# Sums of squares for the q/k norms as token columns on TensorE, and an earlier turn for the decay rows

## The diff under test

The sums of squares of q and k (8 heads' worth) are no longer made as 8 rows of 512 tokens, with 8 matmuls of 512 columns against a selecting column, but as token columns: for each of the 8 tiles and each of the 4 groups of 128 tokens one matmul with the squares as its stationary side and one column of ones as its moving side. Root and reciprocal then work on 128 x 32 elements instead of 8 x 512, and four transposes (lR) bring the result back to rows behind mq 0. The decay rows (gR) are transposed ahead of lz 3 instead of behind it; the totals they come from are taken by VectorE after its third scan instead of its second. The order of the jobs, and of the work on ScalarE and VectorE, follows: ScalarE copies the high part of the decay rows between two Silu, and takes the root behind the exponentials of the decays.

```diff
--- before.py
+++ after.py
@@ -139,8 +139,8 @@
         jobs += [("lx", l, j) for j in range(4)] + [("gc", l, j) for j in range(4)]
         jobs += [("lg", l, j, gate) for j in range(4) for gate in range(2)]
         jobs += [("gc", l, j) for j in range(4, 8)] + [("gba", l), ("gc", l, 8), ("gc", l, 9), ("gT", l)]
-        jobs += [("gc", l, 10), ("gc", l, 11), ("lz", l, 0), ("lz", l, 1), ("gC", l), ("lz", l, 2), ("lz", l, 3), ("gR", l), ("l2", l)]
-        jobs += [("gB", l, h, 1) for h in range(H)] + [("mq", l, 0), ("mq", l, 1)]
+        jobs += [("gc", l, 10), ("gc", l, 11), ("lz", l, 0), ("lz", l, 1), ("gC", l), ("lz", l, 2), ("gR", l), ("lz", l, 3)]
+        jobs += [("gB", l, h, 1) for h in range(H)] + [("l2", l), ("mq", l, 0), ("lR", l), ("mq", l, 1)]
         jobs += [("lb", l, j) for j in range(8)] + [("mq", l, 2)]
         jobs += [("gB", l, h, 0) for h in range(H)] + [("mkv", l, j) for j in range(3)]
         jobs += [(g, l, tt) for g in ("kk", "qk") for tt in range(NT)]
@@ -247,7 +247,7 @@
         colA = sb("colA", [P, DEPTH, NCOL_A])
         colB = sb("colB", [P, DEPTH, NCOL_B])
         ones = sb("ones", [P, P])
-        onecol = sb("onecol", [P, 4 * H])
+        onecol = sb("onecol", [P, 2 * H])
         rs = sb("rs", [P, S])
         tmp = sb("tmp", [P, 2, S])
         small = sb("small", [P, 64])
@@ -350,7 +350,7 @@
         g_x, g_y, g_s, g_s2, g_acc, g_neg, g_rest, g_exp = (
             arena[:, rb["kbe"] + S + 16 * n:rb["kbe"] + S + 16 * n + 16] for n in range(8))
         g_scale = arena[:, rb["kbe"] + S + 128:rb["kbe"] + S + 128 + H]
-        l2row = rs[0:2 * H, :]
+        l2col = arena[:, rb["kbe"] + S + 160:rb["kbe"] + S + 192]
 
         qr = view(rb, "v", 4, S)
         qn, kn = view({"qn": rb["lt"]}, "qn", MH, S), view({"kn": rb["XT"]}, "kn", MH, S)
@@ -875,7 +875,7 @@
                     ps = take(*job)
                     for n, src in enumerate(srcs):
                         pe.wait_ge(*after(*waits[n]))
-                        ins = mm(ps[0:H, 0:S], onecol[:, 2 * H - 1 - n:3 * H - 1 - n], src, start=n == 0, stop=n == H - 1)
+                        ins = mm(ps[0:H, 0:S], onecol[:, H - 1 - n:2 * H - 1 - n], src, start=n == 0, stop=n == H - 1)
                     ins.then_inc(filled(*job), 1)
 
                 split_pair(("lx", l, 0), ("lx", l, 1), ph)
@@ -919,21 +919,25 @@
                         ins = nc.tensor.transpose(ps[0:2 * H, tt * P:(tt + 1) * P], src(tt), ident)
                     ins.then_inc(filled(*job), 1)
 
-                tile("lz", 3)
                 pe.wait_ge(*after("decays", l))
                 to_rows(("gR", l), lambda tt: gN[:, 16 * tt:16 * tt + 2 * H])
-                ps = take("l2", l)
-                for n in range(2 * H):
-                    pe.wait_ge(*after("l2_sq", l, n))
-                    ins = mm(ps[0:2 * H, 0:S], onecol[:, 2 * H - 1 - n:4 * H - 1 - n], l2sq[:, n, :], start=n == 0, stop=n == 2 * H - 1)
-                ins.then_inc(filled("l2", l), 1)
+                tile("lz", 3)
                 if l == 0:
                     pe.wait_ge(*after("sel"))
                 for h in range(H):
                     ps = take("gB", l, h, 1)
                     pe.wait_ge(*after("gc_rows", l))
                     broadcast(ps, H + h, 1).then_inc(filled("gB", l, h, 1), 1)
+                ps = take("l2", l)
+                for n in range(8):
+                    pe.wait_ge(*after("l2_sq", l, n))
+                    for tt in range(NT):
+                        ins = mm(ps[:, 8 * tt + n:8 * tt + n + 1], l2sq[:, n, tt * P:(tt + 1) * P], ones[:, 0:1],
+                                 start=n == 0 and tt == 0, stop=n == 7 and tt == NT - 1)
+                ins.then_inc(filled("l2", l), 1)
                 tile("mq", 0)
+                pe.wait_ge(*after("l2_inv", l))
+                to_rows(("lR", l), lambda tt: l2col[:, 8 * tt:8 * tt + 8])
                 tile("mq", 1)
                 for j in range(8):
                     ps = take("lb", l, j)
@@ -1487,6 +1491,11 @@
                     act.wait_ge(*after("lv", l, j))
                     a(lbb[:, j, :], lbb[:, j, :], ACT.Sqrt).then_inc(up("lsq", l, j), 1)
 
+                def rows_hi(job, n, turn):
+
+                    act.wait_ge(*full(*job))
+                    a(rows[0:2 * H, n, :].bitcast(F32R), bank(*job)[0:2 * H, 0:S], ACT.Copy).then_inc(up("row_hi", l, turn), 1)
+
                 def silu_z(j):
                     if j >= 2:
                         act.wait_ge(*after("lz_used", l, j - 2))
@@ -1502,29 +1511,28 @@
                             a(l2sq[:, q, :], gqkv(q), ACT.Square).then_inc(up("l2_sq", l, q), 1)
                     if j in (2, 9):
                         await_split("lz", l, 1 if j == 2 else 2)
+                    if j == 5:
+                        rows_hi(("gR", l), 1, 0)
                     if j in (5, 8):
                         silu_z(j // 4 - 1)
                 await_split("lz", l, 3)
                 silu_z(2)
                 silu_z(3)
-                act.wait_ge(*full("gR", l))
-                a(rows[0:2 * H, 1, :].bitcast(F32R), bank("gR", l)[0:2 * H, 0:S], ACT.Copy).then_inc(up("row_hi", l, 0), 1)
-                act.wait_ge(*full("l2", l))
-                a(l2row, bank("l2", l)[0:2 * H, 0:S], ACT.Sqrt, bias=EPS6[0:2 * H, :]).then_inc(release("l2", l), 1)
-                act.wait_ge(*read("l2", l))
-                act.sem_inc(up("l2_root", l), 1)
                 act.wait_ge(*after("decays", l))
                 link(a(th(g_exp), gcol4[:, :, 1, :], ACT.Exp))
                 a(gcol4[:, :, 3, :], th(g_rest), ACT.Exp).then_inc(up("exp_gc", l), 1)
                 for h in range(H):
                     act.wait_ge(*full("gB", l, h, 1))
                     a(qg[:, h, :], bank("gB", l, h, 1)[:, 0:S], ACT.Exp).then_inc(up("egb", l, h), 1)
-                act.wait_ge(*after("l2_inv", l))
-                a(rows[0:2 * H, 0, :].bitcast(F32R), l2row, ACT.Copy).then_inc(up("row_hi", l, 1), 1)
-                keep(("mq", l, 0), cq[:, 0, :])
                 for tt in range(NT):
                     act.wait_ge(*read("gB", l, H - 1, 1))
                     a(dtm[:, tt, :, :], dtm[:, tt, :, :], ACT.Exp).then_inc(up("dexp", l, tt), 1)
+                act.wait_ge(*full("l2", l))
+                a(l2col, bank("l2", l)[:, 0:32], ACT.Sqrt, bias=EPS6).then_inc(release("l2", l), 1)
+                act.wait_ge(*read("l2", l))
+                act.sem_inc(up("l2_root", l), 1)
+                keep(("mq", l, 0), cq[:, 0, :])
+                rows_hi(("lR", l), 0, 1)
                 keep(("mq", l, 1), cq[:, 1, :])
                 keep(("mq", l, 2), cq[:, 2, :])
                 keep(("mkv", l, 0), ckv[:, 0, :])
@@ -1660,7 +1668,7 @@
 
             link(v.memset(ones[:, :], 1.0))
             link(v.memset(onecol[:, :], 0.0))
-            link(v.memset(onecol[:, 2 * H - 1:2 * H], 1.0))
+            link(v.memset(onecol[:, H - 1:H], 1.0))
             for n, val in enumerate((1e-6, 1e-5, 0.0, 1.0, 1.0)):
                 link(v.memset(small[:, n:n + 1], val))
             v.memset(zeros, 0.0).then_inc(up("ones",), 1)
@@ -2097,29 +2105,29 @@
                     link(v.tensor_tensor(lbb[:, j, :], lbb[:, j, :], li[:, j, :], ALU.mult))
                     v.tensor_tensor_scan(oc[:, j, :], la[:, j, :], lbb[:, j, :], 0.0, ALU.mult, ALU.add).then_inc(up("lh", l, j), 1)
                     dve.wait_ge(*after("lh", l, j))
-                    if j == 1:
+                    if j == 2:
                         chunk_totals()
 
                 def pair(n, row):
 
                     link(v.tensor_copy(rows[0:H, n, :].bitcast(F32R), row))
                     return v.tensor_tensor(rows[32:32 + H, n, :].bitcast(F32R), row, rows[0:H, n, :], ALU.subtract)
+
+                def rows_lo(job, n, turn):
+
+                    dve.wait_ge(*after("row_hi", l, turn))
+                    v.tensor_tensor(rows[32:PAIR, n, :].bitcast(F32R), bank(*job)[0:2 * H, 0:S], rows[0:2 * H, n, :],
+                                    ALU.subtract).then_inc(release(*job), 1)
+                    dve.wait_ge(*read(*job))
 
                 for j in range(2):
                     dve.wait_ge(*read("lz", l, j))
                     v.tensor_tensor(oc[:, j, :], oc[:, j, :], tmp[:, j % 2, :], ALU.mult).then_inc(up("lz_used", l, j), 1)
+                rows_lo(("gR", l), 1, 0)
+                v.sem_inc(up("gc_rows", l), 1)
                 for j in range(2, 4):
                     dve.wait_ge(*read("lz", l, j))
                     v.tensor_tensor(oc[:, j, :], oc[:, j, :], tmp[:, j % 2, :], ALU.mult).then_inc(up("lz_used", l, j), 1)
-                dve.wait_ge(*after("row_hi", l, 0))
-                v.tensor_tensor(rows[32:PAIR, 1, :].bitcast(F32R), bank("gR", l)[0:2 * H, 0:S], rows[0:2 * H, 1, :],
-                                ALU.subtract).then_inc(release("gR", l), 1)
-                dve.wait_ge(*read("gR", l))
-                v.sem_inc(up("gc_rows", l), 1)
```

(8 more changed lines are left out.)

## The program it belongs to

```python
def l2norm(x):
    return x * lax.rsqrt(jnp.sum(x * x, axis=-1, keepdims=True) + L2_EPS)

# hybrid_layer
qkv = jax.nn.silu(causal_dwconv(jnp.concatenate([gq, gk, gv], axis=-1), gdn_conv_w))
q = l2norm(qkv[..., :GDN_HEADS * GDN_DK].reshape(B, S, GDN_HEADS, GDN_DK))
k = l2norm(qkv[..., GDN_HEADS * GDN_DK:2 * GDN_HEADS * GDN_DK].reshape(B, S, GDN_HEADS, GDN_DK))
beta = jax.nn.sigmoid(gb)
g = -jnp.exp(gdn_a_log) * jax.nn.softplus(ga + gdn_dt_bias)

# gated_delta_rule
gc = jnp.cumsum(g.reshape(B, N, C, H).transpose(0, 1, 3, 2), axis=-1)
decay = jnp.exp(jnp.where(tril, gc[..., :, None] - gc[..., None, :], -jnp.inf))
```

## Where the time went without the edit

| | |
|---|---|
| time, median of 3 runs | 2239.43 us (2236.85 to 2242.36) |
| the profiled execution, its own time | 2236.85 us |
| its span in the trace | 2234.8 us |
| TensorE matmuls busy | 2137.4 us, 96% of the span |
| VectorE busy | 1279.9 us, 57% |
| ScalarE busy | 893.5 us, 40% |
| GpSimd busy | 625.4 us, 28% |

### Profiler output for the unedited kernel

How to read it: one execution, slowest core, us unless ns; L and a number is a source line. 1 busy time by engine, 2 the same in 40 slices (tenths; PEclk the granted TensorE clock), 3 DMA queues, 4 the chain that set the end, 5 groups by cost and what they waited for, 6 DMA issues and landing times. The chain is left out here.

```text
span 2234.8 us, 25471 instructions
## 1 busy us (share of the span) xinstructions
PE 2137.4 (96%) x9696; PEld 1593.6 (71%) x9696; DVE 1279.9 (57%) x1988; ACT 893.5 (40%) x1406; POOL 625.4 (28%) x282
## 2 busy tenths in 40 slices
PE   8999999998999999998999999899999999989997
PEld 6777864766677864767777876677877688667776
DVE  4788845456688845456587734435155876244341
ACT  4432254433432255433473233445234633144441
POOL 2233420333323320333342300124433331001252
PEclk9999999997999999998999999999999999999999
DMA  6323321322222321322221012113232210111132
GB/s 221 103 78 104 109 66 57 125 92 85 85 92 101 118 67 48 115 88 104 78 85 57 11 41 83 38 48 108 95 123 75 69 38 20 57 38 48 57 113 85
DMA packets 48185, 180.24 MB, mean 81 GB/s; under 512 B 5728, under 2 KB 6624, under 8 KB 46658
## 3 DMA queue, kind: packets, MB, share of 16 engines
q1 hardware_dynamic: 47938, 178.49, 23.4%
q10 hardware_dynamic: 128, 0.13, 0.0%
HBM read 163.93 MB, written 14.68 MB: 80 GB/s over the span
## 5 line engine op out<-in xcount | busy, mean ns | idle before, releaser
L2383 POOL TENSOR_TENSOR w_lo<-wraw,w_hi 128x1024 fp32r<-128x1024 f32 (+1 forms) x222 | 550.6, 2482 | 1439.7 <-ACT w_hi L1150 1439.7
L1150 ACT ACTIVATE w_hi<-wraw 128x1024 fp32r<-128x1024 f32 (+1 forms) x222 | 233.7, 1053 | 692.3 <-PE bank L599 437.0
L585 PE MATMUL bank<-h_hi,w_hi 128*128 128x512 f32 (+1 forms) x1584 | 412.1, 402 | 1.1 <-ACT h_hi L1174 1.1
L594 PE MATMUL bank<-h_lo,w_hi 128*128 128x512 f32 (+1 forms) x1584 | 395.2, 392 | 0.2
L599 PE MATMUL bank<-h_hi,w_lo 128*128 128x512 f32 x1552 | 383.5, 389 | 0.0
L585 PEld LDWEIGHTS bank<-h_hi,w_hi 128*128 128x128 f32 (+1 forms) x1584 | 294.2, 189 | 95.1 <-issue 33.4
L594 PEld LDWEIGHTS bank<-h_lo,w_hi 128*128 128x128 f32 (+1 forms) x1584 | 298.3, 188 | 66.8 <-DVE h_lo L1688 1.7
L599 PEld LDWEIGHTS bank<-h_hi,w_lo 128*128 128x128 f32 x1552 | 290.1, 187 | 61.8
L702 PE MATMUL bank<-arena,wdir 128*128 128x512 f32 x256 | 114.3, 598 | 0.0
L856 PE MATMUL bank<-arena,wdir 128*128 128x512 f32 x208 | 97.6, 605 | 0.7 <-DMA wdir<-in_w_direct 0.7
L2294 DVE TENSOR_TENSOR bank<-bank,con 128x128 f32<-128x128 f32 x64 | 19.2, 299 | 132.7 <-PE bank L1068 131.6
(11 more groups left out here) (380 smaller groups left out, 3318.3 us busy)
## 6 DMA issues: line engine op xcount, KB each, us to landing
wraw<-in_w_split SPq DMA_DIRECT2D x220, 512.0 KB, 3.3
wdir<-in_w_direct SPq DMA_DIRECT2D x44, 512.0 KB, 3.3
x_park<-arena SPq DMA_DIRECT2D x3, 2048.0 KB, 6.2
arena<-x_park SPq DMA_DIRECT2D x3, 2048.0 KB, 7.9
hg_park<-arena SPq DMA_DIRECT2D x2, 2048.0 KB, 8.8
arena<-hg_park SPq DMA_DIRECT2D x2, 2048.0 KB, 8.1
arena<-bias_rows SPq DMA_DIRECT2D x2, 1792.0 KB, 7.3
arena<-in_xT SPq DMA_DIRECT2D x2, 1024.0 KB, 7.2
```

The lines of the kernel that those rows point to most:

```text
L585: mm(ps[0:wd, 0:S], hi[:, k, :].bitcast(F32R), h_hi[:, k, :].bitcast(F32R), start=k == 0 and not begun, stop=False)
L594: ins = mm(ps[0:wd, 0:S], hi[:, k, :].bitcast(F32R), h_lo[:, k, :].bitcast(F32R), start=False, stop=bool(parts) and k == KT - 1)
L1150: a(w_hi[:, n % 2, 0:f].bitcast(F32R), wraw[:, n % 2, 0:f], ACT.Copy).then_inc(hi_done, 1)
L2383: nc.gpsimd.tensor_tensor(w_lo[:, n % 2, 0:f].bitcast(F32R), wraw[:, n % 2, 0:f], w_hi[:, n % 2, 0:f], ALU.subtract).then_inc(lo_done, 1)
```

## Forecast, written ahead of the run

TensorE, 96% busy over the changed span, sets the end: 4.4 + 1.8 + 4 + 2 + 0.6 - 1.45 - 1.74 - 1.8 = +7.8 us a layer, about +15 us in all. Predicted 2253 us, range 2241 to 2261.

## On the chip

Slower: a run takes 0.84% more time than it did.

The changed kernel takes 2259.27 us (median of four runs, 2258.31 to 2259.80), the kernel before 2240.89 us beside it: a ratio of 1.0084, 95% interval 1.0065 to 1.0101, so slower by 18.4 us.

The account below looks back on a forecast made before the run.

Parts of the forecast that it names:

- The wait for the decays: Ahead of lz 3, TensorE stands about 4.4 us a layer until VectorE's third scan and two short copies end.
- the 1.8 us set down for the slow clock: In the matmuls behind the new wait for the decays, a slow TensorE clock adds 1.8 us a layer.
- The sums: Sums of squares: 64 one-column instructions replace 16 wide ones of 7.03 us; clock falls, about 11 us, +4 us a layer.
- layer 0 repeats them: All forecast figures are for layer 1; layer 0 was taken to show the same, +7.8 us a layer.
- The transposes back, and mq 0: Four more transposes add 0.6 us a layer; mq 0 behind the sums runs 2 us longer.
- The waits given back: Saved per layer: 1.45 us before the first broadcasts, 1.74 us before the last, about 1.8 us of slow clock behind that.
- the milder case: Clock holds through the one-column work; TensorE instead waits some 3 us for the new roots; total near +12 us.

## Looking back

### Why the prediction was right, and where a term was off

**The outcome.** Forecast was slower, 2253 us; the changed kernel takes 2259.27 us against 2240.89. The main cause has two parts, each undone by itself. One is that TensorE now asks for the transposed decays ahead of the gate tile lz 3, while VectorE takes their totals one scan later: it stands idle for 3.9 us a layer, and lz 3 then runs at a lower clock (0.65 and 0.58 of full speed at its start). With the totals put back behind the second scan alone the wait fell to 1.2 us a layer and the kernel took 2251.36 us, 13.1 us over the 2238.22 us of before beside it instead of 18.4. The other is that the 32 one-column matmuls a layer (64 instructions in the trace) bring TensorE's clock from 1.00 to 0.50 of full speed, so that the sums of squares take 11.4 and 13.1 us instead of 7.03. With the sums put back as 8 wide matmuls (16 instructions, 7.03 us) alone the kernel took 2248.53 us, 10.3 us over before.

**The wait for the decays: right.** The prediction took the end of VectorE's third scan plus two copies against the end of lz 2, about 4.4 us. The trace shows 3.88 us of idle time, ended by the second of the two instructions for the totals, and lz 3 took 7.26 us instead of 5.44, the 1.8 us set down for the slow clock. The wait is 0.5 us shorter than the 4.4 because the totals, which took 0.6 us between the second scan and the work for the third, no longer stand ahead of the third. Part of VectorE's time up to that scan goes into two instructions that take 2.78 and 2.72 us where others of the same shape take 0.69. They were as long in the kernel before, so the change did not bring them, and the forecast, worked out from that kernel's times, held them already:

```profile
1740.30 2.77 DVE L2097 TENSOR_TENSOR arena<-arena 128x512 f32<-128x512 f32 x1
...
1744.36 2.71 DVE L2096 TENSOR_TENSOR arena<-arena 128x512 f32<-128x512 f32 x1
```

After the change GpSimd forms a low part of the weights in SBUF at 1757.72 to 1760.47 and 1761.65 to 1764.47 us; each of the two long instructions starts within one of these times and ends 0.5 to 0.6 us behind it. The Trainium skill, "SBUF — State Buffer", section "Who interferes with whom", says that a VectorE instruction with two SBUF inputs contends with a GpSimd instruction that reads SBUF, and that the one that starts first holds the shared ports for its whole length. The trace agrees: the 0.69 us became 2.78 and 2.72. No run here took that contention away, so this cause is argued, not shown.

**The sums: right in cause, too small in one layer.** The prediction said that 64 one-column instructions save nothing at full clock, and that the clock would fall under them, to about 11 us. In layer 1 they took 11.4 us. The step that was mis-sized is "layer 0 repeats them": in layer 0 the clock fell sooner (0.68 over the first 2.1 us of the sums, against 0.94 over the first 3 us in layer 1), the sums took 13.1 us, and that layer lost 9.8 us over the stretch from lz 2 to the broadcasts behind mq 2, not 7.8; 1.7 of these 2.0 us are the sums. Why the clock fell sooner there stays open. With 128 columns of ones as the moving side, the same 64 instructions and weight loads took 7.41 us at a granted clock of 1.00, which rules out the loads as the reason; with the one-column sums alone in the order of before, behind 11 us without a wait, they still took 11.13 us, with the clock at 0.51 for the last 8.5 of them, which rules out a preceding wait. What the engine did before this fall was one-column matmuls back to back. The Trainium skill, "TensorE: Matmul & The Clock Gate", section "What's actually happening", has the clock gated by how busy TensorE has lately been, between 1.2 and 2.4 GHz, and ties the lower one to idle time. The two levels agree with the granted 0.50 and 1.00. On the cause the measurement differs and decides: the profile counts TensorE busy for 8.50 of the 8.50 us at 0.51.

**The transposes back, and mq 0: right.** Four transposes cost 0.36 us between starts (0.6 was set down), and mq 0 ran 2.3 us longer (2 was set down).

**The waits given back: right but for layer 0's last half microsecond.** The wait of 1.45 us before the decay broadcasts is gone in layer 1 and 0.49 us in layer 0; the wait of 1.74 us (1.76 in layer 0) before the last inverse-norm broadcast and the slow mq 2 behind it are gone in both.

**The sum.** Forecast was +7.8 us a layer; from the start of lz 2 to the broadcasts behind mq 2 the trace shows +7.75 us in layer 1 and +9.78 in layer 0, 17.5 us in all. That layer 1 comes out so close is partly luck: the wait was 0.5 us and the transposes 0.2 us shorter than set down, the sums 0.4 us and mq 0 0.3 us longer. The sum alone gives some 2255 us; the point of 2253 us also leaned to the milder case, in which the clock holds and TensorE waits some 3 us for the roots. That case was made by 128 columns of ones: the wait was then 2.30 us in layer 1 and 1.74 in layer 0, and the kernel took 2248.91 us in its one run.

**What the parts add up to.** The new order alone costs 10.3 us over before (2248.53 against 2238.22) and the columns alone 7.4 us (2245.58), together 17.7 against the 18.4 of the whole change; each has an interval of about 3 us either way, so the two add up as far as the times can tell. In the traces they fall a little short: over the stretch the order alone adds 10.1 us and the columns alone 5.3, together 15.4 against 17.5, and the sums took 24.6 us over both layers in the whole change against 22.7 with the columns alone. Of the order's part, asking early and making late, the late totals are about 5.2 us by the medians, whose intervals overlap, and 7.3 us by the traces. What stays open is the spread outside the changed stretch: between the two layers' stretches the profiled executions of the changed kernels took 553.9 to 556.6 us and that of before 550.7, with lower granted clocks in places that the change doesn't touch (0.94 against 1.00 in one stretch of 60 us), and no run told whether that is chance.

### What to carry to other kernels

Before an engine's work is moved earlier, look up on the other engine's timeline when its input is made, and move that too: here the consumer moved ahead by one tile of 5.4 us while the producer moved back by one scan. Count a matmul that is swapped from a few wide columns to many single ones by its instructions at either clock, 0.11 and 0.22 us each here and two to each of these matmuls, and add the slow start of whatever follows: as many instructions over 128 columns kept the full clock and took 7.4 us instead of 11.4. A wait on the busiest engine costs its length, and 1.4 to 2.5 us of slow work behind it where the clock falls. How long a wait must be for that can't be read from these runs: behind a wait of 1.74 us in the kernel before the clock fell, behind another of 1.74 us, with 128 columns of ones, it did not, nor behind one of 1.17 us.

### What was not expected of the hardware

The clock can fall to half while TensorE shows no idle time: 1.00 in the first 2.5 us of the one-column sums and 0.51 in the 8.5 us behind them, at 100% busy. And it fell at different points of the same work in the two layers, 13.1 against 11.4 us for 64 like instructions. Waits of the same 1.74 us were followed by 8 matmuls in 3.00 us in one place and in 2.09 us in another.
